# V product of a PEER layer: sample tokens from gathered rows on VectorE, prompt tokens with V as the streamed operand

**Profiler page.** The page is one execution under the profiler, slowest core; times in us unless marked ns, Lnnn a source line. Parts: engine busy times, 40 slices in busy tenths (PEclk is TensorE's granted clock), DMA queues, the critical chain, the costliest instruction groups (busy, mean ns, idle before and its releaser), DMA issues. The chain is left out here.

```text
span 1599.1 us, 33294 instructions
## 1 busy us (share of the span) xinstructions
PE 1477.0 (92%) x10641; PEld 1364.3 (85%) x10641; DVE 1053.5 (66%) x2356; ACT 629.8 (39%) x1401; POOL 381.5 (24%) x411
## 2 busy tenths in 40 slices
PE   6999757988796998898999999999999999999997
PEld 5987525876346998898999999999999999999997
DVE  4566896434433389994799999999544444544544
ACT  4423052320104554455544444444444444444443
POOL 1200140010101068987544444444000000000000
PEclk9999778999798999998999999999999999999998
DMA  6430200000403343343333333333444444444444
GB/s 219 139 108 25 114 15 1 1 27 2 188 25 118 113 124 119 119 138 110 104 121 118 118 118 118 118 119 120 142 144 150 152 144 153 149 145 154 147 147 142
DMA packets 87828, 181.02 MB, mean 113 GB/s; under 512 B 10144, under 2 KB 10656, under 8 KB 86752
## 3 DMA queue, kind: packets, MB, share of 16 engines
q1 hardware_dynamic: 87776, 180.32, 34.6%
HBM read 174.05 MB, written 6.22 MB: 113 GB/s over the span
## 5 line engine op out<-in xcount | busy, mean ns | idle before, releaser
L1628 PE MATMUL ph<-xh,hi 128*128 128x320 f32 x1152 | 370.7, 322 | 26.6 <-POOL lo L1532 19.9
L1532 POOL TENSOR_TENSOR lo<-raw,hi 128x256 fp32r<-128x256 f32 x352 | 318.3, 911 | 310.8 <-ACT hi L1548 295.9
L1629 PE MATMUL ph<-xl,hi 128*128 128x320 f32 x1152 | 360.5, 313 | 0.0
L1630 PE MATMUL ph<-xh,lo 128*128 128x320 f32 x1152 | 360.1, 313 | 0.0
L1879 PE MATMUL acc<-xh,hi 128*128 128x320 f32 x1024 | 317.2, 310 | 3.2 <-DVE lo L1865 3.2
L1548 ACT ACTIVATE hi<-raw 128x256 fp32r<-128x256 f32 x576 | 229.9, 416 | 221.5 <-PE ph L1630 211.6
L1880 PE MATMUL acc<-xl,hi 128*128 128x320 f32 x1024 | 317.1, 310 | 0.0
L1881 PE MATMUL acc<-xh,lo 128*128 128x320 f32 x1024 | 317.1, 310 | 0.0
L1628 PEld LDWEIGHTS ph<-xh,hi 128*128 128x128 f32 x1152 | 220.7, 192 | 34.4 <-POOL lo L1532 24.8
L1629 PEld LDWEIGHTS ph<-xl,hi 128*128 128x128 f32 x1152 | 220.8, 192 | 0.0
L1630 PEld LDWEIGHTS ph<-xh,lo 128*128 128x128 f32 x1152 | 220.4, 191 | 0.0
(11 more groups left out here) (352 smaller groups left out, 1829.8 us busy)
## 6 DMA issues: line engine op xcount, KB each, us to landing
raw<-in_uT SPq DMA_DIRECT2D x256, 256.0 KB, 2.7
raw<-in_v SPq DMA_DIRECT2D x256, 256.0 KB, 2.8
wraw<-in_w_in SPq DMA_DIRECT2D x30, 512.0 KB, 3.5
raw<-in_w_q SPq DMA_DIRECT2D x32, 256.0 KB, 2.7
wo<-in_w_out SPq DMA_DIRECT2D x4, 1024.0 KB, 10.8
sth<-in_state_h SPq DMA_DIRECT2D x1, 2048.0 KB, 8.0
out_hgrn_s<-stn SPq DMA_DIRECT2D x1, 2048.0 KB, 7.0
zm<-in_x_rows SPq DMA_DIRECT2D x3, 512.0 KB, 5.0
```

What stands on the lines that cost most here:

```text
L1532: pool.tensor_tensor(wide(lo[u % 4]), raw[u // 2][:, u % 2], wide(hi[u % 4]), ALU.subtract).then_inc(lo_pool, 1)
L1628: pe.matmul(o, hi[s][:, k], xh[:, c], start=begin, stop=False)
L1629: pe.matmul(o, hi[s][:, k], xl[:, c], start=False, stop=False)
L1630: ins = pe.matmul(o, lo[s][:, k], xh[:, c], start=False, stop=end)
```

**Old kernel.**

| | us |
|---|---|
| runs: median (lowest to highest) of 3 | 1603.82 (1597.39 to 1606.19) |
| span of the profiled execution, first to last instruction | 1599.1 |
| stage A (from the end of the queries to the first gates) | about 571 to 772 |
| stage B | about 772 to 1128 |
| V product | about 1131 to 1584 |
| end | 1584 to 1599 |
| PE busy / DVE / ACT / POOL | 1477.0 / 1053.5 / 629.8 / 381.5 |

**Task.**

```python
q = (xb @ w_q).reshape(PEER_BLOCK, PEER_HEADS, 2, D_KEY // 2)
s = jnp.einsum('thpc,pnc->thpn', q, sub_keys)
sv, si = lax.top_k(s, PEER_TOPK)
cand = sv[:, :, 0, :, None] + sv[:, :, 1, None, :]
best, flat = lax.top_k(cand.reshape(...), PEER_TOPK)
idx = i1 * N_KEYS + i2
gate = jax.nn.softmax(best, axis=-1)
act = jax.nn.gelu(jnp.einsum('thkd,td->thk', u_tab[idx], xb), approximate=False)
return jnp.einsum('thk,thkd->td', gate * act, v_tab[idx])
```

**Change tried.** The U product stays as it is, for all 320 tokens. What is done with the sample tokens after it is new.

- `hid` now holds the 256 prompt tokens only. The GELU of the 64 sample tokens goes to a small buffer `sring`, which ScalarE stores to DRAM (`hidden_scratch`) every second block, on its own DMA queue.
- Gates are built for 256 tokens, so `NG` is 64 and `NA` 64.
- The sample tokens' round of the top-k is laid out with heads 0 to 3 in partitions 0 to 63 and heads 4 to 7 in 64 to 127, so that partition p has 64 picks of sample token p mod 64. Their gates stay in `sgate`, their expert numbers in `srow`, and the places of their hidden values in DRAM in `shid`.
- In the V product the prompt's coefficients are stationary and rows of V are streamed: 2 token tiles x 2 halves of 512 columns x 3 = 12 matmuls a block, into 4 PSUM banks in the right orientation. An iteration is 8 blocks (16 iterations); V is loaded a block (512 KB) at a time.
- Meanwhile GpSimd issues 64 indirect DMAs that fetch one hidden value per partition each, then 64 that fetch one row of V (1024 values) per partition each, into 6 row buffers that lie over blocks of `hid` already used. VectorE waits for all hidden values ahead of iteration 5, multiplies them with the gates, and from there on adds up to 6 rows an iteration into two sums.
- At the end one pair of matmuls with `sel` adds the two halves of the partitions; the copies and transposes are gone.

Around it, semaphores of an early part are released for reuse.

```diff
-        NQ, NA = 16, 48
+        NQ, NA = 16, 64
...
-        assert 4 * NG == NT and NA % 2 == 0
+        NSA = NS * LS
+        NPICK = PH * TOPK // 2
+        assert 4 * NG == SEQ and NA % 2 == 0
...
+        hs_dram = nc.dram_tensor("hidden_scratch", [NBLK, NK, NSA], F32).ap()
...
-        hid = big_mem.sb("hid", [P, NBLK, NT])
+        hid = big_mem.sb("hid", [P, NBLK, SEQ])
...
+                def store_samples(b):
+                    dst = hs_dram[bass.ds(b, 2)] if not isinstance(b, int) else hs_dram[b:b + 2]
+                    act.dma_start(dst.rearrange("b e s -> e b s"), sring[:]).then_inc(s_out, 16)
...
                 def gelu(b, q, quarters):
                     act.wait_ge(t_mm, quarters)
-                    act.activation(hid[:, bass.ds(b, 1), :].rearrange("p b t -> p (b t)"), ph[:, q, 0:NT],
-                                   ACT.Gelu).then_inc(h_done, 1)
+                    act.activation(hid[:, bass.ds(b, 1), :].rearrange("p b t -> p (b t)"), ph[:, q, 0:SEQ], ACT.Gelu)
+                    act.activation(sring[:, q], ph[:, q, SEQ:NT], ACT.Gelu).then_inc(h_done, 1)
...
                         if u == 3 and not first:
                             gelu(2 * i - 1, 1, QU + 8 * i)
+                            act.wait_ge(h_done, 2 * i)
+                            store_samples(2 * i - 2)
                         if u == 7:
+                            if not first:
+                                act.wait_ge(s_out, 16 * i)
                             gelu(2 * i, 0, QU + 8 * i + 4)
...
                 def gelu_b(q, quarters, used):
                     act.wait_ge(t_mm, quarters)
                     if used is not None:
                         act.wait_ge(h_used, used)
-                    act.activation(act_h[q][:], ph[:, q, 0:NT], ACT.Gelu).then_inc(g_done, 1)
+                    act.activation(act_h[q][:], ph[:, q, 0:SEQ], ACT.Gelu)
+                    act.activation(sring[:, q], ph[:, q, SEQ:NT], ACT.Gelu).then_inc(g_done, 1)
...
                         if u == 1 and not first:
                             gelu_b(1, q0 + 8 * i, None if second else 2 * i - 2)
+                            act.wait_ge(g_done, 2 * i)
+                            store_samples(2 * i + (NA - 2))
                         if u == 5:
+                            act.wait_ge(s_out, 16 * i + 8 * NA)
                             gelu_b(0, q0 + 8 * i + 4, None if first else 2 * i - 1)
...
-                pe.wait_ge(pk_ready, 3)
-                for i, (c0, w) in enumerate(PT):
+                pe.wait_ge(pk_ready, 2)
+                for i, (c0, w) in enumerate(PT[0:2]):
                     for k in range(3):
                         ins = pe.transpose(ptp[i][:, k, 0:w], picked[0:w, i, k], ident[0:w, 0:w])
                     ins.then_inc(pt_full, 1)
...
+                dve.wait_ge(p_set, 1)
+                link(dve.tensor_single_scalar(pidx[:, 1:2], pidx[:, 0:1], NSA - 1, ALU.bitwise_and))
+                dve.tensor_copy(pcol[:], pidx[:, 1:2])
+                rowf = picked[:, 2, 2, 0:NPICK]
+                link(dve.scalar_tensor_tensor(out=rowf, in0=picked[:, 2, 0, 0:NPICK], scalar=float(NK),
+                                              in1=picked[:, 2, 1, 0:NPICK], op0=ALU.mult, op1=ALU.add))
+                dve.tensor_copy(srow[:], rowf)
+                dve.tensor_scalar(shid[:], rowf, float(NSA), pcol[:, 0:1], ALU.mult, ALU.add).then_inc(s_idx, 1)
...
+        hi = [ring.sb(f"vhi{u}", [P, D], F32R) for u in range(2)]
+        lo = [ring.sb(f"vlo{u}", [P, D], F32R) for u in range(2)]
+        ch = [xh[:, s, 0:SEQ] for s in range(2)]
+        cl = [xl[:, s, 0:SEQ] for s in range(2)]
...
+        EARLY, UN, PER = 32, 8, 6
+        rows = [hflat[:, D * r:D * r + D] for r in range(PER)]
+        sacc = [hflat[:, D * (PER + j):D * (PER + j) + D] for j in range(2)]
...
+        STEPS = NBLK // UN
+        FIRST_ROWS = STEPS - -(-NPICK // PER)
...
+        acc = ps13.ps("acc", [P, 2, 2, 512])
+        psam = ps13.ps("psam", [P, 2, 512])
...
+            @block.gpsimd
+            def _(pool):
+                flat_h = hs_dram.rearrange("b e s -> (b e s)").unsqueeze(1)
+                flat_v = inp["v"].rearrange("b e d -> (b e) d")
+                pool.wait_ge(s_idx, 1)
+                pool.wait_ge(s_out, 8 * NBLK)
+                for k in range(NPICK):
+                    pool.indirect_dma_start(out=hp[:, k:k + 1], out_offset=None, in_=flat_h,
+                                            in_offset=bass.IndirectOffsetOnAxis(ap=shid[:, k:k + 1], axis=0)).then_inc(hp_in, 16)
+                pool.wait_ge(c_lo, EARLY)
+                for k in range(NPICK):
+                    if k >= PER:
+                        pool.wait_ge(row_used, k - PER + 1)
+                    pool.indirect_dma_start(out=rows[k % PER], out_offset=None, in_=flat_v,
+                                            in_offset=bass.IndirectOffsetOnAxis(ap=srow[:, k:k + 1], axis=0)) \
+                        .then_inc(row_in[k % PER], 16)
...
                 def step(i, first):
-                    for u in range(4):
-                        act.wait_ge(t_in[u], 16 * i + (V0 + 16))
-                        if not first:
-
-                            act.wait_ge(v_mm, 4 * i + (u - 2 if u % 2 == 0 else u - 3))
-                        if u % 2 == 0:
-                            act.activation(ch[u // 2], hid[:, bass.ds(2 * i + u // 2, 1), :].rearrange("p b t -> p (b t)"),
-                                           ACT.Copy).then_inc(c_hi, 1)
-                        act.activation(wide(hi[u]), wide(raw[u]), ACT.Copy).then_inc(v_hi, 1)
+                    for u in range(UN):
+                        if not (first and u < 2):
+                            act.wait_ge(v_mm, UN * i + (u - 1))
+                        act.activation(ch[u % 2], hid[:, bass.ds(UN * i + u, 1), :].rearrange("p b t -> p (b t)"),
+                                       ACT.Copy).then_inc(c_hi, 1)
+                        act.wait_ge(v_in[u % 4], 16 * (UN // 4) * i + 16 * (u // 4 + 1))
+                        act.activation(hi[u % 2][:], vraw[u % 4][:], ACT.Copy).then_inc(v_hi, 1)
...
             @block.vector
             def _(dve):
-                def step(i):
-                    for u in range(4):
-                        if u % 2 == 0:
-                            dve.wait_ge(c_hi, 2 * i + (u // 2 + 1))
-                            dve.tensor_tensor(cl[u // 2], hid[:, bass.ds(2 * i + u // 2, 1), :].rearrange("p b t -> p (b t)"),
-                                              ch[u // 2], ALU.subtract).then_inc(c_lo, 1)
-                        dve.wait_ge(v_hi, 4 * i + (u + 1))
-                        dve.tensor_tensor(wide(lo[u]), wide(raw[u]), wide(hi[u]), ALU.subtract).then_inc(v_lo, 1)
-                with dve.Fori(0, STEPS) as i:
-                    step(i)
+                link = linker(dve, dve_chain)
+                link(dve.tensor_tensor(sel[:], ident[:, 0:NSA], ident[:, NSA:2 * NSA], ALU.add))
+                dve.sem_inc(sel_ready, 1)
+
+                def split(i, u):
+                    dve.wait_ge(c_hi, UN * i + (u + 1))
+                    dve.tensor_tensor(cl[u % 2], hid[:, bass.ds(UN * i + u, 1), :].rearrange("p b t -> p (b t)"),
+                                      ch[u % 2], ALU.subtract).then_inc(c_lo, 1)
+                    dve.wait_ge(v_hi, UN * i + (u + 1))
+                    dve.tensor_tensor(lo[u % 2][:], vraw[u % 4][:], hi[u % 2][:], ALU.subtract).then_inc(v_lo, 1)
...
+                def add_row(r, coef, landed, before, new):
+                    dve.wait_ge(row_in[r], landed)
+                    if new:
+                        dve.tensor_scalar(sacc[r % 2], rows[r], coef, None, ALU.mult).then_inc(row_used, 1)
+                    else:
+                        dve.wait_ge(row_used, before)
+                        dve.scalar_tensor_tensor(out=sacc[r % 2], in0=rows[r], scalar=coef, in1=sacc[r % 2],
+                                                 op0=ALU.mult, op1=ALU.add).then_inc(row_used, 1)
...
+                with dve.Fori(0, FIRST_ROWS) as i:
+                    step(i, 0, 0)
+                dve.wait_ge(hp_in, 16 * NPICK)
+                dve.tensor_tensor(scoef[:], hp[:], sgate[:], ALU.mult).then_inc(coef_ready, 1)
+                dve.wait_ge(coef_ready, 1)
+                step(FIRST_ROWS, 0, PER, True)
+                with dve.Fori(FIRST_ROWS + 1, STEPS - 1) as i:
+                    step(i, PER * (i - FIRST_ROWS), PER)
+                step(STEPS - 1, PER * (STEPS - 1 - FIRST_ROWS), NPICK - PER * (STEPS - 1 - FIRST_ROWS))
+                dve.wait_ge(row_used, NPICK)
+                dve.tensor_tensor(sacc[0], sacc[0], sacc[1], ALU.add).then_inc(sums_ready, 1)
...
             @block.tensor
             def _(pe):
                 def step(i, first, last):
-                    for u in range(4):
-                        if u % 2 == 0:
-                            pe.wait_ge(c_lo, 2 * i + (u // 2 + 1))
```

(37 more changed lines are left out.)

189 lines of the change are left out of this document (110 added, 79 removed).

**Predicted.** PE was taken as the bound, busy 92% of the span. Terms of -97.2, -14.2, -5, -3.5, +9.6 and 0 sum to -110.3 us: span 1599.1 to 1488.8, plus 4.7 for the median, 1494 us; range 1480 to 1532.

**After the run.** New time over old: 0.9403, so faster.

The changed kernel takes 1505.99 us (median of 4 runs, 1500.58 to 1510.32) against 1603.47: ratio 0.9403, 95% interval 0.9371 to 0.9435, so some 97 us less. The forecast was 1494 us, in a range of 1480 to 1532.

A forecast was written before the change was run, and what follows sets the result against it.

The forecast's parts named there:

- V product, -97.2 us: V product, prompt tokens: 12 matmuls of 512 columns a block at 231.2 ns instead of 24 of 320; 355.1 against 452.3 us.
- Sixteen blocks, -14.2 us: Sixteen blocks move from stage B to stage A, each without 0.887 us of matmuls with gates; -14.2 us.
- Top-k, -5 us: Sample tokens' top-k in stage A: half-length VectorE instructions let GpSimd in twice as often, recovering 5 of 8.7 us lost.
- The end, -3.5 us: Kernel end: copies and transposes go, so three final additions end sooner; -3.5 us, bounds 0 and -3.9.
- Stores, +9.6 us: Stage B: ScalarE's copy 0.7 us later, 0.4 free, so 0.3 us stall per block pair, 32 pairs; bounds 0 and +22.
- ScalarE's wait for the store to land: Sample stores: ScalarE's wait has 3.5 us and a 63 KB store lands in 1.6 us, so no cost.
- Gathers, 0: V product: 64 value gathers on GpSimd at 1.2 us each arrive before VectorE needs them at block 40; 0 us.
- X: Time in us per GpSimd gather, taken as 1.2; values late by 64X - 108 us, nothing up to 1.69.
- values come late: Rival, V product: X between 1.7 and 3.4 us, VectorE and PE stop at block 40; 1514 us at X = 2; chance 0.22.
- VectorE as the bound while rows are added: Rival, V product: row instructions each wait 0.5 us, 20 us over 11 steps, 1514 us; chance 0.09.
- The stores did not slow stage A: Rival: stores hold stage A as well as B, 45 us instead of 9.6, 1529 us; chance 0.04.
- Slower than before: Rival, V product: gather price takes the whole saving, equal at X = 3.4, 1659 us at X = 4; chance 0.03.

The follow-up runs named there:

- experiment 1: Changed kernel with the sample tokens' hidden-value stores issued by SP instead of ScalarE, in stages A and B; 1486.6 us.
- experiment 2: Changed kernel with ScalarE's wait and store in stage B placed behind the next copy of U instead of ahead of it; 1481.78 us.
- Experiment 5: Changed kernel with VectorE waiting for all 64 hidden-value gathers ahead of block 24 of the V product instead of block 40; 1532.84 us.
- experiment 8: Changed kernel with eight rows added in each eight-block step of the V product instead of six; 1500.48 us.
- experiment 3: The kernel of experiment 2 with SP loading the first four blocks of V ahead of stage B instead of at its end; 1482.71 us.
- experiment 4: The kernel of experiment 2 with SP's first four V loads issued only once the last store of stage B's loop has landed; 1482.74 us.

**Why the prediction was right, and where its terms were off.**

The mechanism of the largest term held. *V product, -97.2 us*: -92.1. Blocks are 2.80 us apart, as far as the last, with PE never waiting:

```profile
1241.64 0.63 PE L1985 MATMUL acc<-vhi,xh 128*128 128x512 f32 x2
...
1244.44 0.63 PE L1985 MATMUL acc<-vhi,xh 128*128 128x512 f32 x2
...
1247.24 0.63 PE L1985 MATMUL acc<-vhi,xh 128*128 128x512 f32 x2
...
1250.05 0.63 PE L1985 MATMUL acc<-vhi,xh 128*128 128x512 f32 x2
```

The price of 231.2 ns was an average over the projection; in the V product the 1536 matmuls settle at 233.4 ns, 3.4 us in all. The other 1.6 us are the first block, 4.42 us long (last heading). The 452.3 us of before hold a start of the same kind, 13 matmuls 0.27 us apart instead of 0.147, 1.6 us; the term left it in on that side and out on the other. The 0.42 us that the prediction gives ScalarE for 256 columns stand in the earlier trace rows for a GELU of 320; the changed kernel's copies of 256 take 0.42 as well, so nothing came of it.

*Sixteen blocks, -14.2 us*: as forecast.

*Top-k, -5 us*: -7.0 over all of stage A, of which 5.8 are at this stall. VectorE's picking pieces are half as long as before, and two GELUs lie 717.32 - 710.91 = 6.41 us apart there, 2.9 us lost where it was 8.7:

```profile
708.93 2.90 DVE L1779 TENSOR_TENSOR hid<-hid,iota 128x1024 f32<-128x1024 f32 x2
711.87 3.30 DVE L1783 TENSOR_TENSOR hid<-hid 128x1024 f32<-128x1024 f32 x2
```

```profile
710.91 0.37 ACT L1594 ACTIVATE hid<-ph 128x256 f32 x1
...
717.32 0.37 ACT L1594 ACTIVATE hid<-ph 128x256 f32 x1
```

*The end, -3.5 us*: as forecast; the first addition starts when the last matmul is done, 1496.92, and two run on end to end.

```profile
1496.92 2.35 DVE L2037 TENSOR_TENSOR hid<-hid,acc 128x1024 f32<-128x1024 f32 x2 [2.01 <-PEq L1889]
```

*Stores, +9.6 us*: this is the step that failed, in size. Place and mechanism were right (experiment 1 removes all of it, experiment 2 all but the late store), and the bounds, 0 to +22, held the 20.2. "0.7 us later" was 0.84: the issue took 0.38 instead of the 0.33 of SP's, and the copy starts another 0.12 behind it. "0.35 us free, 0.4 with the shorter product" was 0.19: I had taken the time at which the fifth matmul starts (1005.13), but what waits is its weight load, which starts 0.05 us after VectorE's end (996.44 against 996.39 above). The trace of before has it at 1005.02:

```profile
1005.02 0.19 PEld L1676 LDWEIGHTS pg<-oh,oh 128*128 128x128 f32 x1
```

1005.02 - 0.05 - 1004.78 = 0.19. The shorter product gave nothing: VectorE's chain from the subtraction to the start of the last one-hot is as long as before, 995.98 - 992.94 = 3.04 us against 1004.37 - 1001.34 = 3.03. 0.84 - 0.19 = 0.65 is what a pair of blocks lost; 29 pairs make 18.9 us, an earlier one lost 0.3, and the late store 0.9, 20.1 us together.

That late store was a term put at nothing: ScalarE's wait for the store to land was to have 3.5 us against a landing of 1.6. The stores landed in 2.4 us at the median and 5.5 at most. In stage A GELUs waited for them 13 times, 10.2 us in all, and nearly every time made it up at once (the distances around block 14 are 4.45 and 2.59 us, together two of 3.52); at block 126 the wait cost 0.9 us.

*Gathers, 0*: right. X came out at 1.42 us (89.4 us from the first issue to the 64th, with the slow first ones), between the 1.2 taken and the free limit of 1.69. That 1.2, a middle between two rows of other instructions, came near it was luck; that the limit left room was not. The last issue was at 1226.1 us, VectorE multiplied the values at 1247.3, 111 us into the stage, and no block there is longer than 2.80. Experiment 5 shows what the rival *values come late* would have cost, and that its formula 64X holds. The page "DMA: Bandwidth & Descriptors" of the Trainium skill (Specifications) gives about 1 us to the first byte of a DMA issued from GpSimd; no run here shows a first byte. What counts in a row of 64 is the distance from one issue to the next, 1.25 us or more.

*The rivals.* VectorE as the bound while rows are added: excluded with six rows, and by experiment 8 even with eight, where by the lengths that I had added up it should have been one. The stores did not slow stage A (245.2 us with them on ScalarE, 245.1 with them on SP). Slower than before needed X above 3.4.

So the prediction missed by 12 us, 0.8%: about 11 in the store, 5 in the price of a matmul and its first block, with 4 us back in stage A and behind it. That these 4 us nearly cancel the 5 is chance; nothing in the forecast foresaw them. The best versions here are experiments 2, 3 and 4, 1482 to 1483 us, some 24 us below the changed kernel; they can't be told apart, so the two attempts at the last 1.8 us showed no further gain.

**What to carry to other kernels.**

A DMA issue and the wait ahead of it cost the queue that they stand in (here 0.67 us from the end of the small GELU to the next copy), whatever the DMA itself costs: put them behind the instruction for which the next engine waits, or on a queue that nobody waits for, and look at what then stands behind them there. A change that both takes work off the bounding engine and reshapes what is left has two prices: here 86 us and 6, and the second would have been a loss without the first (537.7 us against 452.3 with all 320 tokens). Where an engine's budget looks tight by the lengths of its instructions, take the distance between starts.

**What the runs showed of the hardware.**

PE's clock at the start of the V product differs from run to run of nearly the same program. PE waits 2.9 us there for the first rounded block of V. Changed kernel, windows behind that (columns as above, the clock ahead of the DMA share):

```profile
1137.00:1139.50 2.50, 2.50 (x7) 1.93 (x6) 2.01 (x3) 0.54 (x1) 2.19 (x2) 0.50 0.26 70
1141.00:1146.00 5.00, 5.00 (x24) 3.99 (x23) 2.83 (x4) 2.75 (x4) 3.83 (x4) 1.00 0.46 150
```

Experiment 2, the same place:

```profile
1111.00:1113.50 2.50, 2.50 (x11) 2.05 (x12) 2.50 (x3) 1.05 (x2) 2.04 (x2) 1.00 0.14 28
```

After the same idle time most of the first ten matmuls were 0.43 us apart (clock 0.50, 1.2 GHz) in the one and 0.23 us (1.00, 2.4 GHz) in the other; in experiment 3 the slow stretch reached to the 14th. By the lengths of the V products (358.6 to 361.4 us) that is 0 to 2.8 us at the start of this stage, more than experiments 3 and 4 could win in all. Of the eight profiles with these matmuls and this wait, seven have such a stretch, beginning between the first and the sixth matmul; experiment 2's is the one without. What decides it was not tried.
